# One of the two rests of the normalised x in the routing moves from the vector engine to GpSimd

## The diff under test

Behind the power of block 1, in the two norms before the experts, GpSimd waits until ScalarE has rounded block 0 of x, and subtracts the high part from the whole. The vector engine no longer does this subtraction; it waits for the rounding of block 1 and for GpSimd's rest, and does the rest of block 1 alone. The semaphore x_rest counts on as before, block 0 first.

```diff
@@ -589,6 +589,10 @@
                 for b in range(TB):
                     n += 1
                     power(n, slice(b, b + 1))
+                if turn in (0, 2):
+                    pool.wait_ge(sem("x_rounded"), turn + 1)
+                    pool.tensor_tensor(x_lo[:, 0, :], x_res[:, 0, :], x_hi[:, 0, :].bitcast(F32), ALU.subtract)\
+                        .then_inc(sem("x_rest"), 1)
 
 
         hq = ar(0, HG_HEADS, T)
@@ -2503,9 +2507,9 @@
                 choose(layer)
                 shift(1)
                 place_slots(layer)
-                for b in range(TB):
-                    dve.wait_ge(sem("x_rounded"), 2 * layer + b + 1)
-                    rest(x_lo[:, b, :], x_res[:, b, :], x_hi[:, b, :]).then_inc(sem("x_rest"), 1)
+                dve.wait_ge(sem("x_rounded"), 2 * layer + 2)
+                dve.wait_ge(sem("x_rest"), 2 * layer + 1)
+                rest(x_lo[:, 1, :], x_res[:, 1, :], x_hi[:, 1, :]).then_inc(sem("x_rest"), 1)
                 less_top()
 
             def choose(layer):
```

## The program it belongs to

```python
def post_norm(x, y, g, b):
    return layer_norm(DEEPNORM_ALPHA * x + y.astype(x.dtype), g, b)

for layer in range(DEPTH):
    ...
    x = post_norm(x, mixed @ w_o[layer], ln_mix_g[layer], ln_mix_b[layer])
    moe_out = hier_moe(x, w_group[layer], ...)
    x = post_norm(x, moe_out, ln_ffn_g[layer], ln_ffn_b[layer])

def hier_moe(x, w_group, b_group, w_router, b_router, w_gate, w_up, w_down):
    ...
    probs_g = jax.nn.softmax((xf @ w_group + b_group).astype(jnp.float32), axis=-1)
    p_top, g_idx = lax.top_k(probs_g, 1)
    logits_e = (xf @ w_router + b_router).astype(jnp.float32).reshape(T, N_GROUPS, EXPERTS_PER_GROUP)
    ...
    w_top, e_local = lax.top_k(probs_in, TOP_K_IN_GROUP)
    ...
    h = jax.nn.silu(jnp.einsum('td,edf->tef', xf, w_gate)) * jnp.einsum('td,edf->tef', xf, w_up)
    y = jnp.einsum('tef,efd->td', h * gates[:, :, None].astype(h.dtype), w_down)
```

## Baseline

| what | value |
|---|---|
| median of three runs | 911.65 us |
| the profiled execution | 911.45 us |
| its span | 909.7 us |
| busy, TensorE matmul | 887.2 us (98%) |
| busy, vector engine | 503.1 us (55%) |
| busy, ScalarE | 391.9 us (43%) |
| busy, GpSimd | 37.5 us (4%) |
| the chain that ended last | PE 81%, DVE 8%, ACT 4%, DMA 3% |
| granted TensorE clock | 1.00 |

### Profiler output for the unedited kernel

The page is one execution under the profiler, slowest core; times in us unless marked ns, Lnnn a source line. Parts: engine busy times, 40 slices in busy tenths (PEclk is TensorE's granted clock), DMA queues, the critical chain, the costliest instruction groups (busy, mean ns, idle before and its releaser), DMA issues.

```text
span 909.7 us, 13460 instructions
## 1 busy us (share of the span) xinstructions
PE 887.2 (98%) x5395; PEld 679.5 (75%) x5395; DVE 503.1 (55%) x752; ACT 391.9 (43%) x531; POOL 37.5 (4%) x73
## 2 busy tenths in 40 slices
PE   8999999999999999999999999999999999999998
PEld 7978998945443699878545445899877888888887
DVE  4798876712111855526211118465668777777576
ACT  3755653232222436551322215345545555555441
POOL 8000010000000000000000000000001000000010
PEclk9999999999999999999999999999999999999999
DMA  9934418889999474329599995354543655546711
GB/s 319 314 96 137 140 47 274 328 300 410 409 410 391 133 245 155 110 77 366 190 410 410 409 401 182 121 182 164 181 155 119 215 187 185 185 138 231 231 47 46
DMA packets 102828, 205.78 MB, mean 226 GB/s; under 512 B 6896, under 2 KB 57840, under 8 KB 102768
## 3 DMA queue, kind: packets, MB, share of 16 engines
q1 hardware_dynamic: 101184, 202.14, 62.4%
q10 hardware_dynamic: 1584, 2.81, 0.9%
HBM read 203.87 MB, written 1.05 MB: 225 GB/s over the span
## 4 chain that ended last, share of the span: by engine, by line
PE 81%; DVE 8%; ACT 4%; DMA 3%; issue 2%; SPq 1%; DVEq 0%; ACTq 0%
PE psum L708 78%; DVE w_lo L2093 3%; DMA raw<-in_w_kv_shared 2%; ACT w_hi L1618 1%; ACT arena L1618 1%; DMA raw<-in_a_w_in 1%; SPq L360 1%; DMA x_res<-in_x 1%; ACT L1618 1%; DVE stats L2362 1%; DVE x_res L2375 1%; DVE x_res L2382 0%; ACT x_slots L1618 0%; DVE xt L2114 0%; PE psum L1483 0%
## 5 line engine op out<-in xcount | busy, mean ns | idle before, releaser
L708 PE MATMUL psum<-xt,w_hi 128*128 128x256 f32 (+1 forms) x1056 | 255.9, 323 | 3.9 <-DVEq L2807 1.7
L2093 DVE TENSOR_TENSOR w_lo<-raw,w_hi 128x2048 fp32r<-128x2048 f32 x88 | 200.9, 2288 | 49.2 <-ACT w_hi L1618 46.1
L708 PE MATMUL psum<-xt,w_lo 128*128 128x256 f32 x704 | 198.4, 282 | 0.0
L708 PEld LDWEIGHTS psum<-xt,w_hi 128*128 128x128 f32 x1056 | 177.3, 190 | 21.6 <-issue 2.8
L1618 ACT ACTIVATE w_hi<-raw 128x2048 fp32r<-128x2048 f32 (+1 forms) x90 | 169.9, 1892 | 39.7 <-PE psum L708 24.5
L708 PEld LDWEIGHTS psum<-xt,w_lo 128*128 128x128 f32 x704 | 134.0, 190 | 0.0
L708 PE MATMUL psum<-w_hi,xt 128*128 128x512 f32 (+1 forms) x368 | 113.1, 379 | 3.2 <-DVE w_lo L2093 1.9
L1618 ACT ACTIVATE arena<-psum 128x512 f32<-128x512 f32 (+2 forms) x70 | 40.9, 602 | 124.8 <-PE psum L708 82.5
L708 PE MATMUL psum<-lo_as_raw,x_slots 128*64 128x512 f32 x176 | 80.8, 596 | 0.0
L708 PE MATMUL psum<-hi_as_raw,x_slots 128*64 128x512 f32 x176 | 80.8, 596 | 0.0
L708 PEld LDWEIGHTS psum<-w_hi,xt 128*128 128x128 f32 x368 | 67.2, 189 | 16.6 <-DVE xt L2114 2.4
(11 more groups left out here) (267 smaller groups left out, 1247.7 us busy)
## 6 DMA issues: line engine op xcount, KB each, us to landing
hi_as_raw<-in_gate_up SPq DMA_DIRECT2D x44, 512.0 KB, 8.0
lo_as_raw<-in_gate_up SPq DMA_DIRECT2D x44, 512.0 KB, 9.6
raw<-in_ffn_w_up SPq DMA_DIRECT2D x44, 512.0 KB, 4.5
raw<-in_gate_up SPq DMA_DIRECT2D x40, 512.0 KB, 7.4
raw<-in_a_w_in SPq DMA_DIRECT2D x26, 512.0 KB, 7.0
raw<-in_w_down SPq DMA_DIRECT2D x24, 512.0 KB, 10.9
raw<-in_attn_w_in SPq DMA_DIRECT2D x24, 512.0 KB, 5.0
raw<-in_ffn_w_down SPq DMA_DIRECT2D x22, 512.0 KB, 4.2
```

What stands on the lines that cost most here:

```text
L708: return pe.matmul(o, l, r, start=start, stop=stop, skip_group_check=skip)
L2093: return dve.tensor_tensor(w_half(h, w_lo), w_half(h, raw), w_half(h, w_hi).bitcast(F32), ALU.subtract).then_inc(lo_split, 1)
```

## Timing with the edit

New time over old: 1.0044, so close to no change.

The kernel with the change takes 914.68 us in the median of 10 runs (912.62 to 917.43), the kernel before, run beside it, 910.35 us. The ratio is 1.0044 with a 95% interval of 1.0024 to 1.0063: the change costs about 4.0 us by this ratio (4.3 us by the two medians).

What follows compares the result with a forecast made beforehand. TensorE was taken as the bound, vector-engine routing just ahead. First layer 0.8 to 1.3 us plus second 0.4 to 0.9 us net gave 1.2 to 2.2 us, likeliest 1.6: 913.3 us, within 910.6 to 915.6.

Steps and rivals of the forecast that it cites:

- That the two engines shut each other out, and by how much: Second-layer ranking: the vector instruction at 426.46 waits for GpSimd until about 427.5 to 427.9, moving all behind by 1.0 to 1.5 us.
- GpSimd's pass: The added GpSimd pass of 128x1024 over SBUF, estimated at 1.7 to 2.2 us, running into the ranking of the experts.
- What the delay costs TensorE up to the gather: Held ranking makes TensorE wait: 0.8 to 1.3 us in the first layer, 0.4 to 0.9 us net in the second.
- the 0.62 us given back: Second layer's gather no longer waits for the vector engine's rests: at most 0.62 us gained.
- The sum of 1.2 to 2.2 us: Total added time over both layers, likeliest 1.6 us, or 0.2%.
- That taking the rest off the vector engine could only give time back: Removing block 0's rest ahead of the gather gives at most 0.62 us in the second layer, nothing in the first.
- were there no exclusion, the time would be about 911.0 us: Whole-kernel time of about 911.0 us if GpSimd and the vector engine did not keep each other out.
- The strongest rival, a GpSimd pass of 4 us: fp32r-rounded GpSimd pass takes some 4 us, holding the vector engine in both layers: about 917 us; slower overall given 0.07.

## Afterwards

### Why the prediction was right or wrong

**The main cause.** The change takes block 0's rest from its old place, as the last but one instruction of the vector engine before the gather, and puts it on GpSimd beside the ranking of the experts. TensorE then idles longer at up to four places (its waits for the ranking, and the stretches between gather and experts, in both layers), and its granted clock falls to 0.50 behind such stretches far more often. Of 17 executions of the change none had a mean clock of 0.999 or more, of 72 of the kernel before 59 had. One fall made twelve matmuls take 4.49 us and not 2.79 us, 1.70 us more. Over all 175 timed executions with a clock on record, with a level of its own for each kernel and one slope for all, 0.001 of mean clock goes with 1.09 us. The change's two series lie at 0.9952 in the mean and the kernel before at 0.9993, which makes about 4.5 us of their mean difference of 5.6 us; about 1.1 us is left for the waits themselves. Counted by falls the clock's part is smaller: a profile with one fall has a mean clock of 0.998 and that with three 0.994, so 0.0041 is about two falls, or 3.4 us. Both splits are estimates over several chips; that the clock falls, and what one fall costs, is shown in the rows.

**Two ways lead there.** One is the held ranking. With GpSimd writing zeros in place of the subtraction, the ranking was on time and the time was 911.86 us, where the change took 915.99 us on the same chip. The other goes with the rest no longer standing right ahead of the gather, and is seen as idling between gather and experts. The kernel whose GpSimd wrote zeros idled 2.91 and 2.88 us there (1.57 and 1.87 us in the first trace of the kernel before, 2.27 and 1.71 us in its second), and was still 1.0041 of the kernel before. Leaving the rest out altogether, with no work moved to GpSimd, gave 1.0042, with less work. Both rests kept on the vector engine, and only a wait and an empty instruction added on GpSimd, gave 1.0011, with 1 inside the interval. Block 0's rest moved up beside the ranking on the vector engine, with GpSimd untouched, gave 1.0063.

**That the two engines shut each other out, and by how much: right.** The scaling of the logits, with two inputs in SBUF, took 1.49 and 1.66 us beside GpSimd's subtraction, and 0.24 us beside its writes. It isn't so for every instruction: the one before it, with one 20-column input in SBUF and one in PSUM, took 0.23 us beside the subtraction. The Trainium skill, in "SBUF — State Buffer", section "Who interferes with whom", says that a vector instruction with two SBUF inputs contends with a GpSimd instruction that reads SBUF, not with one that only writes it; these runs agree, with 1.49 us against 0.24 us.

**GpSimd's pass: a little short.** I put it at 1.7 to 2.2 us, from 0.75 us for 320 columns; it took 2.39 us. Plain proportion would have given 2.4 us.

**What the delay costs TensorE up to the gather: right.** I forecast 0.8 to 1.3 us in the first layer, and the count of the chosen tokens came 1.24 us later against the work ahead of it; in the second I forecast 0.4 to 0.9 us net of the 0.62 us given back, and the gather came 0.61 us later.

**The sum of 1.2 to 2.2 us: too small.** The measured loss is about 4.0 us, and 7.1 us when the change was timed again. The step that failed is that the sum ended at the gather, with all that follows at its old length and the clock's cost at nothing. Up to the gather the traces give 1.24 and 0.61 us, 1.85 us together, as forecast. But in the two traces the time from the gather's start to the first expert matmul grew from 5.57 to 6.39 us in the first layer, and the matmuls behind it ran at half clock, which cost another 1.70 us. What is missing is mostly the clock. That the median of 914.68 us lay within 910.6 to 915.6 us is in part luck: the range was counted from 911.65 us, and the kernel before took 910.35 us beside the change. When the change was timed again it took 915.99 us, outside the range.

**That taking the rest off the vector engine could only give time back: wrong.** I put this at up to 0.62 us gained in the second layer and nothing in the first. The wait of 0.62 us did go, but the kernel that leaves the rest out and adds nothing was 3.8 us slower than the kernel before. For the same reason "were there no exclusion, the time would be about 911.0 us", that is, a little faster than before, was wrong: with GpSimd only writing there is no exclusion at the scaling, and the time was 1.0041 of the kernel before.

**The strongest rival, a GpSimd pass of 4 us: not what happened.** The pass took 2.39 us.

**What stays open.** TensorE takes a branch between the gather and the experts. Why a second block of its instructions is fetched there when the rest isn't right ahead of the gather isn't shown, nor is it shown that this fetch makes the idling longer. The second fetch goes with the place of the rest in 11 of 11 profiles, though TensorE's own instructions are the same but for one kernel with added filler matmuls. In the second layer there is one fetch in all of them and the branch still took from 3.30 to 5.54 us. The Trainium skill, in "Runtime: NRT & Kernel Launch", section "Instruction fetch mechanics", says that a taken branch whose target isn't in the buffer makes the engine wait for a fetch of the target's page; the fetches beside the branch agree, of 16 KB each. Nor is it settled which idle stretch costs the clock: it fell behind 1.19 us of idling in one execution and held behind 2.98 us in another, and one kernel's single trace had it fall behind 2.91 us and hold behind 2.88 us. The Trainium skill, in "TensorE: Matmul & The Clock Gate", section "What's actually happening", says that the gate grants the clock by how busy the array has lately been and knows two levels only; the windows agree with the levels, 0.50 and 1.00.

### What to carry to other kernels

An engine that is idle on the profile's page isn't free: before work is moved to GpSimd, see which instructions of the vector engine read two SBUF inputs at that time, and whether one of them leads TensorE. Where TensorE is nearly always busy, price an added wait not only by its length but by what the clock may do behind it, and compare the granted clock of every execution, not of one profile. And test a move in parts: leaving the moved work out altogether, which looked like a sure gain, cost 3.8 us, about what the change cost when it was first measured.

### What the runs showed of the hardware that was not expected

Taking an instruction of 1.17 us off the vector engine, with TensorE's program unchanged, made the kernel 1.0042 times as long. TensorE's branch ahead of the experts lasted 3.30 to 5.54 us, though its own program was the same. A vector instruction of 20 columns with two inputs in SBUF was held for 1.49 and 1.66 us by one GpSimd subtraction, where it took 0.24 us alone. The clock fell to 0.50 after idle stretches as short as 1.07 and 1.19 us, with the counting matmuls of 16 columns right behind them, in three of four profiles in which the first layer's ranking was held and no filler stood in its wait. A GpSimd subtraction of 128x1024 took 2.39 us, twice the 1.22 us of the vector engine for the same.
